# Normalizing the keys of a latent attention two heads at a time

## The chip, the cores and the metric

The kernel runs on one core of a Trainium2 chip. The metric is the time of one execution on the device in microseconds (us), given as the median of several runs. The engines are PE (TensorE, matmuls), DVE (VectorE), ACT (ScalarE), POOL (GpSimd) and SP (SyncE, which issues all DMAs here). Every engine runs its own list of instructions strictly in order; they meet only in semaphores.

## What is computed

The kernel computes four transformer layers on 512 tokens (and 256 context tokens, 768 in all, in its first layers). The first is an even layer with latent attention beside a gated linear attention (GLA). The change concerns the keys of the latent attention:

```python
kv = jnp.dot(rms_norm(kv_lat, kv_norm), w_ukv).reshape(bsz, n, A_HEADS, A_NOPE + A_V)
k = jnp.concatenate(
    [kv[..., :A_NOPE], jnp.broadcast_to(k_rope[:, :, None, :], (bsz, n, A_HEADS, A_ROPE))], axis=-1)
q = rms_norm(q, q_gain)
k = rms_norm(k, k_gain)
```

There are 8 heads; a key has 64 rows of its own (A_NOPE) and 32 position rows (A_ROPE) that all heads share. The root mean square of a head's key is taken over all 96, so that each head scales the shared position rows by its own factor. The rotary embedding then turns the position rows of queries and keys.

## The kernel before

Features lie on partitions and tokens on the free axis, 768 columns wide. A class `Latent` does the stage between GLA and attention. Each list is written out by hand, one method for each engine: `pe`, `act`, `dve`, `pool`, `sync`. The stage goes through 20 groups n of rows that are normalized alike: n = 0 to 3 are the GLA outputs, 4 to 11 the query heads, 12 to 19 the key heads. For each of them:

- `square` (ACT) squares the rows into SQ[n % 2];
- `sums` (PE) adds the squares over the partitions with a matmul by ones, into PSUM, and spreads the sum over all rows;
- `factor` (ACT) makes the factor from it with a logarithm and an exponential, into RS[n % 2];
- `normed` (DVE) multiplies the rows by gain and factor in one instruction.

The ACT list goes `factor(4 + h)`, `square(6 + h)` for h = 0 to 15, so that the squares are two groups ahead of the factors. Keys are projected by `k_tile` (PE), one tile p for heads 2p and 2p + 1, to 128 partitions of PSUM; DVE multiplies them by RKV, the factor of the latent's own norm, with one instruction for each head (line 1649), into rows 0 to 63 of that head's KH. The shared position rows are scaled by their gain (KR), turned on POOL (lines 1607 to 1611), and copied by one broadcast DMA into rows 64 to 95 of all eight KH (line 1601); `normed` then scales all 96 rows of a head. Queries are turned after `normed`: SP swaps halves by DMA (`swap`), POOL multiplies by the cosine (line 1616), DVE by the sine and adds (`roped`, lines 1628 and 1631). Other instructions that the prediction needs: `q_ropes` (DVE, line 1659), `q_pair` (ACT, 1565), `value` (PE, 1422) with `value_out` (ACT, 1574).

The attention after it, `att_mla`, works in steps: `scores` (PE, line 2198), `maxima` (DVE, 2305), `exps` (ACT, 2269), transposes (PE, 2211), values. PE issues `scores(0)` and three value projections in `first_values`; then every one of PE, ACT and DVE passes `Latent.wait`, which holds it until all keys and queries are done. `scores(1)` writes the same PSUM banks as `scores(0)`, and so waits for the exponentials of step 0, head by head.

Of the kernel before, what the change touches and what calls it, by code (L numbers as in the profile page):

```python
# [77 lines left out]
def program(nc, tokens, cond, weights, vec, con, gate_w, rpb, late, lam_in, out):  # L78
    ctx = ExitStack()
    with ctx:  # L80
# [1227 lines left out]
        class Latent:  # L1308


            def __init__(self):
                self.SQ = view(TMP, 2, N)
                self.RS = view(TMP + 1536, 2, N)
                self.T1 = view(TMP + 3072, 2, L)[64:96, :, :]
                self.SW = view(TMP + 4096, 4, L)[64:96, :, :]
                self.KR = SB[64:96, TMP + 6144:TMP + 6144 + N]
                self.KW = SB[64:96, TMP + 6912:TMP + 6912 + L]
                self.KT = SB[64:96, TMP + 7424:TMP + 7424 + L]
                self.SQL = PROJ[:, GK:GK + 2, :]
                self.SUMQ = PROJ[:, GQ, :]  # L1320
                self.SUMKV = PROJ[:, GQ + 1, :]
                self.RKV = PROJ[:, ROW, :]
                self.RC = STAT[:, 57:63]
                self.QL = PROJ[:, QLAT:QLAT + 6, :]
                self.KVL = PROJ[:, KVLAT:KVLAT + 2, :]
                self.uq, self.ukv = FIRST_TILE["uq"], FIRST_TILE["ukv"]
# [4 lines left out]
            def head(self, n):  # L1331

                if n < 4:
                    return OT[:, n, :], 128, vec_("gla_norm", n)
                if n < 12:
                    return QH[:, n - 4, :], 96, vec_("q_gain", 0, 96)
                return KH[:, n - 12, :], 96, vec_("k_gain", 0, 96)

# [25 lines left out]
            def k_tile(self, pe, p):  # L1364
# [3 lines left out]
                if p < 2:  # L1368
                    pe.wait_ge(sem("lat_gain"), 8)
                    pe.wait_ge(sem("q_out"), 6 + 2 * p)  # L1370
                else:
                    pe.wait_ge(sem("k_out"), 2 * p - 2)
                for c in range(2):
# [16 lines left out]
            def sums(self, pe, n):  # L1390
# [12 lines left out]
                for b, lo, hi in halves(N):  # L1403
                    last = pe.matmul(PS[0:parts, self.sum_bank(n) + b, 0:hi - lo], ONES[0:deep, 0:parts], self.SQ[0:deep, n % 2, lo:hi],
                                     start=True, stop=True)
                last.then_inc(sem("hd_summed"), 1)
# [5 lines left out]
            def value(self, pe, b):  # L1412
                t = self.ukv + 2
                if b == 0:
                    pe.wait_ge(sem(f"w_ready{t % SLOTS}"), (t // SLOTS + 1) * 16)
                    pe.wait_ge(sem("hd_log"), 19)
                if b == 2:
                    pe.wait_ge(sem("hd_log"), 20)
                if b >= 4:
# [6 lines left out]
            def pe(self, pe):  # L1426
# [19 lines left out]
                last.then_inc(sem("lat_summed"), 1)  # L1446
                for h in range(16):
                    if h in (1, 2, 4):
                        self.q_tile(pe, {1: 3, 2: 4, 4: 5}[h])
                    if h in (5, 7, 9, 11):  # L1450
                        self.k_tile(pe, (h - 5) // 2)
                    self.sums(pe, 4 + h)

            def first_values(self, pe, att):

                pe.wait_ge(sem("k_out"), 8)
                pe.wait_ge(sem("hd_done"), 4)
                pe.wait_ge(sem("hd_normed"), 14)
                att.scores(pe, 0)
                for b in range(3):  # L1460
# [36 lines left out]
            def square(self, act, n):  # L1497
# [6 lines left out]
                elif n >= 12:  # L1504
                    act.wait_ge(sem("k_out"), n - 11)
                    if n < 14:
                        act.activation(self.SQ[64:96, n % 2, :], PROJ[64:96, GLR, :], ACT.Square)
                    x, parts = x[0:64], 64
                act.activation(self.SQ[0:parts, n % 2, :], x, ACT.Square).then_inc(sem("hd_squared"), 1)

            def factor(self, act, n):
                _, parts, _ = self.head(n)
                rs = self.RS[0:parts, n % 2, :]
                act.wait_ge(sem("hd_summed"), n + 1)
                if n >= 2:
                    act.wait_ge(sem("hd_normed"), n - 1)
# [4 lines left out]
                else:  # L1521
                    eps, scale, unit = EPSV[0:parts, 7:8], 1.0 / parts / UNIT_K, EPSV[0:parts, 10:11]
                act.activation(rs, self.wide(self.sum_bank(n), parts), ACT.Ln, bias=eps, scale=scale).then_inc(sem("hd_log"), 1)
# [3 lines left out]
            def act(self, act):  # L1527
                act.preload_act_table_set("natural_log_exp_and_others")
                act.wait_ge(sem("gla_out"), 12)
                act.activation(self.KR, PROJ[64:96, GLR, :], ACT.Identity, bias=NIL[64:96], scale=vec_("k_rope_gain")[64:96])\  # L1530
                   .then_inc(sem("lat_rows"), 1)
                self.square(act, 0)
                self.square(act, 1)
# [19 lines left out]
                act.activation(self.RC, self.RC, ACT.Exp, bias=EPSV[:, 8:9], scale=-0.5).then_inc(sem("kv_factor"), 1)  # L1553
                for h in range(16):
                    if h in (2, 4):
                        self.q_pair(act, 1 + h // 2)
                    self.factor(act, 4 + h)
                    if h < 14:
                        self.square(act, 6 + h)
# [26 lines left out]
            def sync(self, sp):  # L1586
# [3 lines left out]
                for h in range(8):  # L1590
# [6 lines left out]
                    if h == 0:  # L1597
                        sp.wait_ge(sem("krope_turned"), 3)
                        sp.wait_ge(sem("gla_gated"), 1)
                        sp.wait_ge(sem("lat_summed"), 2)  # L1600
                        sp.dma_start(KH[64:96, :, :], self.KR.unsqueeze(1).broadcast_to([32, 8, N])).then_inc(sem("krope_moved"), 16)

            def pool(self, g):
# [8 lines left out]
                for h in range(8):  # L1612
                    g.wait_ge(sem("hd_normed"), 4 + h + 1)
                    if h >= 2:
                        g.wait_ge(sem("hd_done"), 2 * h - 2)
                    g.tensor_tensor(self.T1[:, h % 2, :], QH[64:96, h, 0:L], mla[0], ALU.mult).then_inc(sem("hd_cos"), 1)

            def normed(self, v, n):
                x, parts, gain = self.head(n)
                v.wait_ge(sem("hd_rs"), n + 1)  # L1620
                if n == 12:
                    v.wait_ge(sem("krope_moved"), 80)
                v.scalar_tensor_tensor(x, x, gain, self.RS[0:parts, n % 2, :], ALU.mult, ALU.mult).then_inc(sem("hd_normed"), 1)

            def roped(self, v, h):
# [7 lines left out]
            def dve(self, v):  # L1633
# [6 lines left out]
                v.tensor_tensor(z, OT[:, :, :], z, ALU.mult).then_inc(sem("gla_gated"), 1)  # L1640
                for h in range(16):
                    if h == 1:
                        self.q_ropes(v, 1)
                    if h in (6, 8, 10, 12):
                        p = (h - 6) // 2
                        self.k_projected(v, p)
                        v.wait_ge(sem("kv_factor"), 3)
                        for a in range(2):
                            v.tensor_tensor(KH[0:64, 2 * p + a, :], self.wide(self.bank(p), 128)[64 * a:64 * a + 64, :],
                                            self.RKV[64 * a:64 * a + 64, :], ALU.mult).then_inc(sem("k_out"), 1)  # L1650
                    self.normed(v, 4 + h)
                    if 2 <= h < 10:
                        self.roped(v, h - 2)

            def q_ropes(self, v, g):
# [5 lines left out]
            def wait(self, eng):  # L1661
                eng.wait_ge(sem("hd_done"), 16)
                eng.wait_ge(sem("hd_normed"), 20)


# [1818 lines left out]
```

## Time and profile before

| what | value |
|---|---|
| median of 3 runs | 2299.87 us (2299.77 to 2302.57) |
| the profiled execution, own time | 2301.47 us |
| its span, first to last instruction | 2299.7 us |
| PE busy | 2225.6 us, 97% |
| DVE busy | 1206.2 us, 52% |
| ACT busy | 1002.8 us, 44% |
| POOL busy | 367.0 us, 16% |

The stage that is changed lies between about 320 and 434 us of the span. A row of the timeline gives the start of an instruction (or of a run of alike ones, with xcount), how long it took, its engine, the line of the kernel, operation, output and input, and in square brackets how long the engine had been idle before it, and who released it. A chain row gives start, length and the instruction that the end of the execution depended on at that time.

### The profile page before, as it was taken

The numbers are of one execution on the slowest core, as the hardware profiler recorded it, in microseconds if no ns is written. First come the engines' busy times: TensorE is split into PE (matmuls) and PEld (weight loads), VectorE is DVE, ScalarE is ACT, GpSimd is POOL, SyncE is SP. The second block draws the span as 40 slices with busy tenths as digits, with TensorE's granted clock in tenths as the row PEclk, the third lists the DMA queues.
The fourth block names the chain that finished last, engine by engine and source line by source line (L and its number), as shares of the span: only waits on it lengthen the run. The fifth ranks groups of instructions, "written<-read, shape, count | busy, mean of one in ns | idle before, by whom it ended". The sixth has DMA issues, their size and how long they took to land.

```text
span 2299.7 us, 32205 instructions
## 1 busy us (share of the span) xinstructions
PE 2225.6 (97%) x12178; PEld 1748.7 (76%) x12178; DVE 1206.2 (52%) x1872; ACT 1002.8 (44%) x1681; POOL 367.0 (16%) x243
## 2 busy tenths in 40 slices
PE   6999999999999999999999999999999999999998
PEld 4898765567868887777866788888888667888886
DVE  6640554544452205744555476664555755766645
ACT  5431436644254425644255443342333764333423
POOL 1332001000333431030001200014300011000143
PEclk9999999999999999999999999999999999999999
DMA  7124231200231222134410333333344103333331
GB/s 309 50 69 152 100 140 22 107 1 1 65 124 60 80 67 84 43 99 131 130 43 20 92 92 99 93 91 100 92 134 127 33 28 92 98 94 91 96 97 46
DMA packets 59150, 200.87 MB, mean 87 GB/s; under 512 B 8139, under 2 KB 8651, under 8 KB 58764
## 3 DMA queue, kind: packets, MB, share of 16 engines
q1 hardware_dynamic: 59020, 199.08, 27.5%
q8 instruction: 88, 1.44, 0.2%
q14 instruction: 42, 0.34, 0.1%
HBM read 187.19 MB, written 2.10 MB: 82 GB/s over the span
## 4 chain that ended last, share of the span: by engine, by line
PE 88%; DVE 5%; ACT 5%; issue 2%; DMA 1%; POOL 0%; SPq 0%; DVEq 0%; ACTq 0%; POOLq 0%
PE PS L905 7%; PE PS L903 7%; PE PS L904 7%; PE PS L2198 5%; PE PS L2909 4%; PE PS L2907 4%; PE PS L2908 3%; PE PS L2225 3%; PE PS L2211 3%; PE PS L1865 3%; PE PS L1096 2%; PE PS L1098 2%; PE PS L1097 2%; PE PS L1360 2%; PE PS L1825 2%; PE PS L1238 2%
## 5 line engine op out<-in xcount | busy, mean ns | idle before, releaser
L903 PE MATMUL PS<-H_HI,W_SPLIT 128*128 128x512 f32 x672 | 265.7, 395 | 0.0
L905 PE MATMUL PS<-H_HI,W_SPLIT 128*128 128x512 f32 x672 | 265.2, 395 | 0.0
L904 PE MATMUL PS<-H_LO,W_SPLIT 128*128 128x512 f32 x672 | 264.8, 394 | 0.0
L511 POOL TENSOR_TENSOR W_SPLIT<-WT,W_SPLIT 128x1024 fp32r<-128x1024 f32 x43 | 104.6, 2434 | 612.8 <-ACT W_SPLIT L500 495.5
L477 ACT ACTIVATE W_SPLIT<-WT 128x1024 fp32r<-128x1024 f32 x80 | 84.8, 1060 | 267.3 <-PE PS L905 267.3
L3257 DVE TENSOR_TENSOR W_SPLIT<-WT,W_SPLIT 128x1024 fp32r<-128x1024 f32 x80 | 98.0, 1225 | 150.1 <-ACT W_SPLIT L477 150.0
L1304 POOL TENSOR_TENSOR OUT_HALF<-WT,OUT_HALF 128x512 fp32r<-128x512 f32 x48 | 71.3, 1487 | 608.3 <-ACT OUT_HALF L1262 608.3
L3243 DVE TENSOR_TENSOR G_LO<-SB,G_HI 128x512 fp32r<-128x512 f32 x43 | 100.4, 2335 | 109.0 <-ACT G_HI L3056 109.0
L904 PEld LDWEIGHTS PS<-H_LO,W_SPLIT 128*128 128x128 f32 x672 | 126.3, 188 | 30.2 <-issue 0.5
L903 PEld LDWEIGHTS PS<-H_HI,W_SPLIT 128*128 128x128 f32 x672 | 126.3, 188 | 29.7 <-issue 0.5
L905 PEld LDWEIGHTS PS<-H_HI,W_SPLIT 128*128 128x128 f32 x672 | 126.4, 188 | 29.5
L2909 PE MATMUL PS<-G_HI,W_SPLIT 128*128 128x512 f32 x344 | 135.3, 393 | 0.0
L2907 PE MATMUL PS<-G_HI,W_SPLIT 128*128 128x512 f32 x344 | 134.8, 392 | 0.1
L2908 PE MATMUL PS<-G_LO,W_SPLIT 128*128 128x512 f32 x344 | 134.3, 390 | 0.0
L2316 DVE CUSTOM_DVE_ANT_0 SB<-PS,SB 128x512 f32<-128x512 f32 (+3 forms) x160 | 78.7, 527 | 68.9 <-PE PS L2198 66.0
L1171 DVE TENSOR_TENSOR W_SPLIT<-WT,W_SPLIT 128x1024 fp32r<-128x1024 f32 x42 | 51.5, 1226 | 114.5 <-ACT W_SPLIT L1133 114.5
L2073 POOL TENSOR_TENSOR W_HALF<-WT,W_HALF 128x512 fp32r<-128x512 f32 x60 | 82.4, 1375 | 164.5 <-ACT W_HALF L1902 164.5
L1133 ACT ACTIVATE W_SPLIT<-WT 128x1024 fp32r<-128x1024 f32 x42 | 44.5, 1060 | 145.9 <-PE PS L1098 98.4
L2211 PEld LDWEIGHTS PS<-SB 128*128 128x128 f32 x640 | 71.1, 142 | 45.7 <-issue 35.0
L3054 ACT ACTIVATE W_SPLIT<-WT 128x1024 fp32r<-128x1024 f32 x39 | 41.4, 1061 | 142.7 <-PE PS L2909 142.7
L2211 PE MATMUL PS<-SB 128*128 128x128 f32 x640 | 91.9, 281 | 8.2 <-ACT SB L2278 6.4
L2278 ACT ACTIVATE SB<-PS 128x512 f32<-128x512 f32 x88 | 49.2, 577 | 107.8 <-PE PS L2211 107.4
(405 smaller groups left out, 5460.8 us busy)
## 6 DMA issues: line engine op xcount, KB each, us to landing
WT<-weights SPq DMA_DIRECT2D x313, 512.0 KB, 3.6
SB<-SB SPq DMA_DIRECT2D x128, 64.0 KB
SB<-weights SPq DMA_DIRECT2D x13, 512.0 KB, 12.9
XT<-tokens SPq DMA_DIRECT2D x8, 768.0 KB, 9.8
SB<-rpb SPq DMA_DIRECT2D x8, 384.0 KB, 3.9
HT<-rpb SPq DMA_DIRECT2D x8, 384.0 KB, 3.7
out<-HT SPq DMA_DIRECT2D x4, 512.0 KB, 2.7
SB<-late SPq DMA_DIRECT2D x1, 1280.0 KB
```

The source lines that it names most:

```text
L477: act.activation(W_SPLIT[:, s % 2, 0, :], W[:, slot, :], ACT.Copy).then_inc(sem("w_hi"), 1)
L511: g.tensor_tensor(w[:, 1, :], W[:, (g0 + t) % SLOTS, :], w[:, 0, :].bitcast(F32), ALU.subtract).then_inc(sem("w_lo"), 1)
L903: pe.matmul(PS[:, s, :], hi, H_HI[:, c, :], start=(c == 0), stop=False)
L904: pe.matmul(PS[:, s, :], hi, H_LO[:, c, :], start=False, stop=False)
L905: last = pe.matmul(PS[:, s, :], lo, H_HI[:, c, :], start=False, stop=(c == KC - 1))
L2198: last = pe.matmul(PS[p:p + qe - qb, self.bank(s, a) + at // 512, at % 512:at % 512 + e - b], self.q_of(pair, a)[:, qb:qe], self.k_of(pair ...
L2211: last = pe.transpose(PS[:, 4 + k % 2, (b - b0) * 128:(b - b0) * 128 + 128], self.p(s, b // nb)[:, (b % nb) * 128:(b % nb) * 128 + 128], I ...
L2907: pe.matmul(PS[:, n, :], hi, ghi, start=first, stop=False)
L2908: pe.matmul(PS[:, n, :], hi, glo, start=False, stop=False)
L2909: last = pe.matmul(PS[:, n, :], lo, ghi, start=False, stop=(u == FC - 1))
L3243: v.tensor_tensor(lo, G[:, t, :], hi.bitcast(F32), ALU.subtract).then_inc(sem("g_lo"), 1)
L3257: v.tensor_tensor(W_SPLIT[:, s % 2, 1, :], W[:, slot, :], W_SPLIT[:, s % 2, 0, :].bitcast(F32), ALU.subtract)\
```

## The change

Key heads are taken in pairs. Group n = 12 + p now is a pair p = 0 to 3, so there are 16 groups instead of 20.

- DVE multiplies a projected pair by RKV in one instruction on 128 partitions, into a new buffer KN[p % 2] (`keys_out`); `keys_normed` then writes each head's 64 rows to KH, scaled by gain and factor.
- ACT squares, takes the logarithm and the exponential once for a pair. The squares of the position rows are made once for all (KR_SQ).
- PE adds a pair's squares with a block matrix of ones (`pair`), and the position rows' squares with a second accumulating matmul of 32 rows.
- The position rows reach KH by POOL: for each head one multiplication of KR by the head's factor, since a pair's factors lie on rows 0 to 63 and 64 to 127, POOL reads KR where it is or a copy of it on rows 0 to 31 (KR_LOW). That copy is made by one DMA in place of the broadcast.
- The lists of DVE and PE are put in another order, and the waits are renumbered.

```diff
@@ Latent.__init__, head
+                self.KR_LOW = SB[0:32, TMP + 6144:TMP + 6144 + N]
+                self.KR_SQ = SB[64:96, TMP + 7936:TMP + 7936 + N]
+                self.KN = PROJ[:, QLAT + 4:QLAT + 6, :]
-                return KH[:, n - 12, :], 96, vec_("k_gain", 0, 96)
+                return self.KN[:, n % 2, :], 128, vec_("k_gain")
@@ k_tile, sums, pe, first_values
-                    pe.wait_ge(sem("k_out"), 2 * p - 2)
+                    pe.wait_ge(sem("k_out"), p - 1)
+                    if n < 12:
+                        last = pe.matmul(dst, ONES[0:deep, 0:parts], self.SQ[0:deep, n % 2, lo:hi], start=True, stop=True)
+                    else:
+                        pe.matmul(dst, pair, self.SQ[:, n % 2, lo:hi], start=True, stop=False)
+                        last = pe.matmul(dst, ONES[64:96, 0:128], self.KR_SQ[:, lo:hi], start=False, stop=True)
-                for h in range(16):
+                for h in range(12):
                     if h in (1, 2, 4):
                         self.q_tile(pe, {1: 3, 2: 4, 4: 5}[h])
-                    if h in (5, 7, 9, 11):
-                        self.k_tile(pe, (h - 5) // 2)
+                    if h in (5, 7, 8, 9):
+                        self.k_tile(pe, {5: 0, 7: 1, 8: 2, 9: 3}[h])
                     self.sums(pe, 4 + h)
-                pe.wait_ge(sem("k_out"), 8)
+                pe.wait_ge(sem("k_out"), 4)
                 pe.wait_ge(sem("hd_done"), 4)
                 pe.wait_ge(sem("hd_normed"), 14)
+                pe.wait_ge(sem("krope_turned"), 5)
@@ square, factor, act
                     act.wait_ge(sem("k_out"), n - 11)
-                    if n < 14:
-                        act.activation(self.SQ[64:96, n % 2, :], PROJ[64:96, GLR, :], ACT.Square)
-                    x, parts = x[0:64], 64
-                if n >= 2:
+                if n >= 14:
+                    act.wait_ge(sem("hd_normed"), 2 * n - 14)
+                    act.wait_ge(sem("krope_turned"), 3 + 2 * (n - 13))
+                elif n >= 2:
                     act.wait_ge(sem("hd_normed"), n - 1)
+                act.activation(self.KR_SQ, PROJ[64:96, GLR, :], ACT.Square)
-                for h in range(16):
+                for h in range(12):
                     if h in (2, 4):
                         self.q_pair(act, 1 + h // 2)
                     self.factor(act, 4 + h)
-                    if h < 14:
+                    if h < 10:
                         self.square(act, 6 + h)
@@ sync, pool
                         sp.wait_ge(sem("krope_turned"), 3)
-                        sp.wait_ge(sem("gla_gated"), 1)
-                        sp.wait_ge(sem("lat_summed"), 2)
-                        sp.dma_start(KH[64:96, :, :], self.KR.unsqueeze(1).broadcast_to([32, 8, N])).then_inc(sem("krope_moved"), 16)
+                        sp.dma_start(self.KR_LOW, self.KR).then_inc(sem("krope_moved"), 16)
+                g.wait_ge(sem("krope_moved"), 80)
+                g.wait_ge(sem("gla_gated"), 1)
+                for p in range(4):
+                    g.wait_ge(sem("hd_rs"), 13 + p)
+                    for a in range(2):
+                        rows = (self.KR_LOW, self.KR)[a]
+                        g.tensor_tensor(KH[64:96, 2 * p + a, :], rows, self.RS[64 * a:64 * a + 32, p % 2, :], ALU.mult)\
+                         .then_inc(sem("krope_turned"), 1)
@@ dve, wait
+            def keys_normed(self, v, p):
+                x, _, gain = self.head(12 + p)
+                v.wait_ge(sem("hd_rs"), 13 + p)
+                for a in range(2):
+                    rows = slice(64 * a, 64 * a + 64)
+                    v.scalar_tensor_tensor(KH[0:64, 2 * p + a, :], x[rows], gain[rows], self.RS[rows, p % 2, :], ALU.mult, ALU.mult)\
+                     .then_inc(sem("hd_normed"), 1)
+            def keys_out(self, v, p):
+                self.k_projected(v, p)
+                v.wait_ge(sem("kv_factor"), 3)
+                v.wait_ge(sem("tile_used"), self.uq + 6)
+                if p >= 2:
+                    v.wait_ge(sem("hd_normed"), 12 + 2 * p - 2)
+                    v.wait_ge(sem("hd_squared"), 12 + p - 1)
+                v.tensor_tensor(self.KN[:, p % 2, :], self.wide(self.bank(p), 128), self.RKV, ALU.mult).then_inc(sem("k_out"), 1)
-                for h in range(16):
+                for h in range(8):
...
+                    if h == 6:
+                        self.keys_out(v, 0)
                     self.normed(v, 4 + h)
-                    if 2 <= h < 10:
+                    if h >= 2:
                         self.roped(v, h - 2)
+                self.keys_out(v, 1)
+                self.roped(v, 6)
+                self.keys_normed(v, 0)
+                self.keys_out(v, 2)
+                self.roped(v, 7)
+                self.keys_normed(v, 1)
+                self.keys_out(v, 3)
+                self.keys_normed(v, 2)
+                self.keys_normed(v, 3)
                 eng.wait_ge(sem("hd_normed"), 20)
+                eng.wait_ge(sem("krope_turned"), 11)
```

## Rows read from the trace of the kernel before

**Rows 1.** The page: its span and its chain by engine.

```profile
span 2299.7 us, 32205 instructions
...
PE 88%; DVE 5%; ACT 5%; issue 2%; DMA 1%; POOL 0%; SPq 0%; DVEq 0%; ACTq 0%; POOLq 0%
```

**Rows 2.** The chain that ended last, stretch 318 to 500 us.

```profile
416.48 8.10 PE PS L1404 x12
424.58 3.89 PE PS L2198 x8
428.47 5.15 PE PS L1422 x12
433.62 2.58 PE PS L2198 x8
```

**Rows 3.** Timeline of ACT, 318 to 470 us.

```profile
333.72 0.90 ACT L1523 ACTIVATE SB<-PS,SB 128x768 f32<-128x768 f32 x1 [5.81 <-PE PS L1404]
...
395.65 0.93 ACT L1525 ACTIVATE SB<-SB 96x768 f32<-96x768 f32 x1
...
419.06 0.90 ACT L1523 ACTIVATE SB<-PS,SB 96x768 f32<-96x768 f32 x1
419.99 0.93 ACT L1525 ACTIVATE SB<-SB 96x768 f32<-96x768 f32 x1
420.83 0.83 ACT L1509 ACTIVATE SB<-SB 64x768 f32<-64x768 f32 x1
...
425.55 0.93 ACT L1525 ACTIVATE SB<-SB 96x768 f32<-96x768 f32 x1
428.82 0.90 ACT L2269 ACTIVATE SB<-PS,SB 128x768 f32<-128x768 f32 x1 [2.34 <-DVE SB L2305]
```

**Rows 4.** Timeline of DVE, 318 to 470 us.

```profile
394.13 1.27 DVE L1623 SCALAR_TENSOR_TENSOR HT<-HT,SB 96x768 f32<-96x768 f32 x1 [0.99 <-ACT SB L1525]
...
396.93 1.94 DVE L1649 TENSOR_TENSOR SB<-PS,SB 64x768 f32<-64x768 f32 x2
...
401.46 1.01 DVE L1623 SCALAR_TENSOR_TENSOR HT<-HT,SB 96x768 f32<-96x768 f32 x1
402.50 1.67 DVE L1628 TENSOR_TENSOR SB<-SB 32x512 f32<-32x512 f32 x1
404.27 0.68 DVE L1631 TENSOR_TENSOR HT<-SB 32x512 f32<-32x512 f32 x1
...
427.75 1.82 DVE L2305 TENSOR_REDUCE SB<-PS 128x1 f32<-128x768 f32 x2 [0.22 <-PE PS L2198]
```

**Rows 5.** Timeline of POOL, 318 to 470 us.

```profile
337.11 1.48 POOL L1609 TENSOR_TENSOR SB<-SB 32x512 f32<-32x512 f32 x1 [9.40 <-DMA SB<-SB]
...
393.29 1.30 POOL L1616 TENSOR_TENSOR SB<-HT,SB 32x512 f32<-32x512 f32 x1 [5.53 <-DVE HT L1631]
397.05 1.25 POOL L1616 TENSOR_TENSOR SB<-HT,SB 32x512 f32<-32x512 f32 x1 [2.46 <-DVE HT L1631]
401.57 2.06 POOL L1616 TENSOR_TENSOR SB<-HT,SB 32x512 f32<-32x512 f32 x1 [3.27 <-DVE HT L1631]
```

**Rows 6.** POOL's lines: duration min/median/max in ns, first and last start.

```profile
L511 POOL TENSOR_TENSOR W_SPLIT<-WT,W_SPLIT x43: 2422/2429/2591, 1536.0 to 2271.5; 128x1024 fp32r<-128x1024 f32 x43
L1616 POOL TENSOR_TENSOR SB<-HT,SB x8: 1253/1282/2057, 363.7 to 405.1; 32x512 f32<-32x512 f32 x8
```

**Rows 7.** Windows: length, busy PE, PEld, DVE, ACT, POOL, granted clock, DMA.

```profile
397.40:399.70 2.30, 0.00 (x0) 0.00 (x0) 2.24 (x3) 1.71 (x3) 0.90 (x1) 1.00 0.10 19
399.70:402.50 2.80, 2.78 (x5) 1.41 (x6) 2.60 (x4) 2.73 (x4) 0.93 (x1) 0.52 0.06 12
...
422.00:424.40 2.40, 2.40 (x5) 1.02 (x5) 0.63 (x1) 1.71 (x2) 0.00 (x0) 0.50 0.00 0
```

**Rows 8.** Timeline of PE, 318 to 470 us.

```profile
395.91 1.45 PE L1404 MATMUL PS<-SB 97*96 97x512 f32 x4
```

**Rows 9.** Timeline of SP, 318 to 470 us.

```profile
332.79 2.77 SPq L1581 DMA_DIRECT2D SB<-SB  x4
```

More of the change, by code:

```diff
@@ L1403, in sums @@
                 for b, lo, hi in halves(N):
-                    last = pe.matmul(PS[0:parts, self.sum_bank(n) + b, 0:hi - lo], ONES[0:deep, 0:parts], self.SQ[0:deep, n % 2, lo:hi],
-                                     start=True, stop=True)
+                    dst = PS[0:parts, self.sum_bank(n) + b, 0:hi - lo]
+                    if n < 12:
[3 more added lines that the diff above has]
+                        last = pe.matmul(dst, ONES[64:96, 0:128], self.KR_SQ[:, lo:hi], start=False, stop=True)
                 last.then_inc(sem("hd_summed"), 1)
@@ L1415, in value @@
                     pe.wait_ge(sem(f"w_ready{t % SLOTS}"), (t // SLOTS + 1) * 16)
-                    pe.wait_ge(sem("hd_log"), 19)
+                    pe.wait_ge(sem("hd_log"), 15)
                 if b == 2:
-                    pe.wait_ge(sem("hd_log"), 20)
+                    pe.wait_ge(sem("hd_log"), 16)
                 if b >= 4:
@@ L1521, in factor @@
                 else:
-                    eps, scale, unit = EPSV[0:parts, 7:8], 1.0 / parts / UNIT_K, EPSV[0:parts, 10:11]
+                    eps, scale, unit = EPSV[0:parts, 7:8], 1.0 / 96 / UNIT_K, EPSV[0:parts, 10:11]
                 act.activation(rs, self.wide(self.sum_bank(n), parts), ACT.Ln, bias=eps, scale=scale).then_inc(sem("hd_log"), 1)
@@ L1620, in normed @@
                 v.wait_ge(sem("hd_rs"), n + 1)
-                if n == 12:
-                    v.wait_ge(sem("krope_moved"), 80)
                 v.scalar_tensor_tensor(x, x, gain, self.RS[0:parts, n % 2, :], ALU.mult, ALU.mult).then_inc(sem("hd_normed"), 1)
+            def keys_normed(self, v, p):
[13 more added lines that the diff above has]
+                v.tensor_tensor(self.KN[:, p % 2, :], self.wide(self.bank(p), 128), self.RKV, ALU.mult).then_inc(sem("k_out"), 1)
             def roped(self, v, h):
@@ L1640, in dve @@
                 v.tensor_tensor(z, OT[:, :, :], z, ALU.mult).then_inc(sem("gla_gated"), 1)
-                for h in range(16):
+                for h in range(8):
                     if h == 1:
                         self.q_ropes(v, 1)
[L1644 to L1650, printed above, removed]
+                    if h == 6:
+                        self.keys_out(v, 0)
                     self.normed(v, 4 + h)
-                    if 2 <= h < 10:
+                    if h >= 2:
                         self.roped(v, h - 2)
+                self.keys_out(v, 1)
[7 more added lines that the diff above has]
+                self.keys_normed(v, 3)
             def q_ropes(self, v, g):
@@ L3437 @@
     put("q_gain", a["ev_q_gain"])
-    put("k_gain", np.concatenate([a["ev_k_gain"].reshape(-1)[0:64], np.ones(32, np.float32)]))
+    put("k_gain", np.tile(a["ev_k_gain"].reshape(-1)[0:64], 2))
     put("k_rope_gain", a["ev_k_gain"])
```

## The prediction

> **What bounds the kernel now.** I read the page first. PE makes up 88% of the chain of waits, so a change to ACT, DVE and POOL pays only where PE waits for them [rows 1]. Then the chain over the stage: up to the query heads it is nearly all matmuls, from about 392 us on it goes through ACT and DVE until three key sums, `scores(0)`, the values and `scores(1)` end it on PE [rows 2]. So what the change can win lies between 397 and 434 us. PE needs of these 37 us what its matmuls take, the rest is waiting. Last the timelines of ACT, DVE and POOL there: key heads go through ACT, which takes Ln 0.90, Exp 0.93 and Square 0.83 for each in unbroken order, so a pair of heads costs some 5.3 us of ACT [rows 3]. The squares stand two groups ahead, so DVE's work for one head runs beside ACT's for the next. The last factor is ready at 426.5 (425.55 + 0.93) and the last `normed` adds 1.0, so that `Latent.wait` opens at 427.5, while `scores(1)` starts only at 433.6, since PE first issues `scores(0)` and the values [rows 2, 3]. The gate thus has room: after it come DVE's maxima (the exponentials start 1.07 after the maxima's start) and 0.9 for the first exponential, and 427.5 + 2.1 is 4 us ahead of PE [rows 3, 4]. That room matters below.
>
> **What each part costs.** *PE.* A sum of two halves takes 1.45 as shown, some 1.3 of it its own (the next run of matmuls starts before it ends) [rows 8]; the depth of a matmul is not in the rows as a cost. Four pair sums with twice the matmuls are 4 x 2.6 = 10.4 against 8 x 1.3 = 10.4: nothing. *ACT* loses 8 x 2.66 + 2 x 0.83 = 22.9 and gets 4 x 2.66 + 0.83 (KR_SQ) = 11.5, 11 us less [rows 3]. KR_SQ stands before the first squares; ACT idles 5.81 us soon after, waiting for PE, so it costs nothing (0.8 if that cover were gone) [rows 3]. *DVE* loses four of its eight multiplications by RKV, each 0.97 [rows 4]: 3.9 less. The scaling stays eight instructions of 1.01 each. *SP* keeps one DMA in that place, smaller, and sheds two waits; the swaps queue behind it as before. A swap lands some 4.3 us after its first issue (332.79 to 337.11) [rows 5, 9], and in the new order each of the last two has over 6 us. *POOL* gets eight multiplications of 32 x 768, which the trace does not have. 512 columns take 1.25 to 1.30 undisturbed, 1024 take 2.43, the one on 32 partitions and the other on 128 [rows 5, 6]; 768 lie midway, 1.85. Bounds: 1.25 below, 2.43 above, the last if reading rows 0 to 31 and writing rows 64 to 95 costs something; no row has that. I take 1.85, as columns are what the rows vary with. The Trainium skill (GPSIMD Engine Reference, 3.1 Elementwise) gives 4497 ns for a two-input operation of 2048 columns, an estimate of 1.69 for 768, and its 4.1 Engine selection advises VectorE for such work; with 1.69 the gate below would open 1.0 earlier and the forecast would fall by about 0.3.
>
> **POOL and DVE shut each other out.** At 401.46 DVE's `normed` runs 1.01; POOL's multiplication starts at 401.57 and takes 2.06 instead of 1.25, ending 1.16 after `normed`; DVE's next product starts at 402.50 and takes 1.67 instead of 0.68, ending 0.54 after POOL [rows 4, 5]. At 394.13 a `normed` takes 1.27, since POOL was busy from 393.29 on [rows 4, 5]. So of two such instructions the second starts in earnest some 0.12 before the end of the first, and they take turns. The multiplications from PSUM at 396.93 and POOL's at 397.05 did not touch each other [rows 4, 5]. The new waits of `factor` 14 and 15 for POOL's multiplications are met: they ask for those of two pairs before (413.3, when `factor` 14 is due at 420.7), and so is that of `first_values`. In the new order every `keys_normed` meets a POOL multiplication that the same factor releases.
>
> **The new order, instruction by instruction.** Up to 396.9 nothing differs. DVE: `keys_out(0)` 396.9 to 397.9, query group 10 to 398.9, `roped(4)` to 400.5, group 11 (its factor ends at 400.6 on ACT, since ACT's previous Exp ends at 396.6 [rows 3], the pair's square runs 398.0 to 398.8, and Ln and Exp follow), `roped(5)`, stretched by POOL's cosine, to 404.2; `keys_out(1)` to 405.2. ACT: the second pair's square stands ahead of the first pair's factor in its list, so that factor, whose sum PE has ready at 403.2 (`k_tile(2)` 398.0, then the sum), waits for 405.3 + 0.8 and ends at 407.9.
>
> From here a ring closes. `factor` 13 stands behind `square` 14, which needs `keys_out(2)`, which stands on DVE behind both `keys_normed(0)`, which need factor 12. So a pair's round is: first `keys_normed` 1.05; POOL's first 1.85, in which DVE's second is shut out; that second 1.0; `keys_out` 0.96 (POOL's second multiplication runs beside it); square 0.85; Ln and Exp 1.85; with 0.24 off for the two overlaps, 7.3. The old list took 5.56 for two heads (419.99 to 425.55) [rows 3]. Factors: 407.9, 415.2, 422.55. `square` 15 ends at 420.8, and the last sum starts.
>
> Its speed is the clock's. After 2.3 us without a matmul (397.4 to 399.7) the granted clock was 0.52 of full, the lower of the two levels (1.2 GHz), for 2.8 us; and at 422.0 to 424.4 it still was 0.50, after a thin stretch, so that twelve matmuls took 8.10 and `scores(0)` 3.9 where `scores(1)` took 2.6 [rows 2, 7]. In the new order PE stands still for some 2 to 4.7 us before 420.8, so I take the lower level: last sum 5.2 to 426.0, `scores(0)` 3.9, values 5.15, end 435.1. (At full clock it would be 431.1.)
>
> DVE and POOL from 422.55: `keys_normed` 423.6, POOL 425.3, `keys_normed` 426.2, POOL 427.95; the last factor is there at 427.9 (426.0 + 1.85), and the same again: 428.9, 430.65, 431.55, 433.3. `Latent.wait` now also wants all of POOL's, so it opens at 433.3 instead of 427.5: 5.8 later, of which the room takes most. Maxima from 433.35, first exponential 434.4 to 435.3: `scores(1)` starts at 435.4 where PE alone would be ready at 435.1; its second head waits for the second exponential until 436.3, so that it ends at 438.5. Before it was 433.62 + 2.58 = 436.2 [rows 2]. **Sum: 2.3 us later.** What follows is PE's and ACT's chain as before, which hands the shift on; I see no wait for a DMA behind it that would take it back.
>
> The profiled execution took 2301.47, span 2299.7, 1.6 above the median of 2299.87. 2301.47 + 2.3 = 2303.8 for a like execution, and on the median 2299.87 + 2.3, rounded, **2302.2**. A measurement of this kernel tells some 0.2% (4.6 us) from no change, so this counts as none.
>
> **Rivals.** *A, the forecast* (0.60). Its own range comes from the clock and POOL's price: the gate's time holds 6 times the price (twice in the ring, four times at the end). At 1.25 the gate opens at 429.7, and PE (last sum from 419.6, lower level) is ready at 433.9, 0.3 later than before; at 2.1 the gate is 1.5 later than mine, the shift 3.8; a lower clock that lasts through `scores(0)` (5.2 instead of 3.9) makes PE ready at 436.4, a shift of 2.8. So 2300.1 to 2303.7.
>
> *B, POOL does not stand in DVE's way* (0.15): its multiplications run beside `keys_normed`. Then a round is 5.6 rather than 7.3, square 15 ends at 417.5, and the gate is open at 425.7. At full clock PE is done with the values at 428.0 (417.6 + 2.6 + 2.6 + 5.15), 5.6 earlier than before, and the first exponential is there; at the lower clock at 431.9, 1.7 earlier: 2294.3 to 2298.2, the second the likelier, since PE stands still before 417.6 too. The undisturbed 397.05 speaks for it, had it not a PSUM input beside it; 394.13 and 401.57 speak against it [rows 4, 5]. The Trainium skill (SBUF — State Buffer, Who interferes with whom) has the same exclusion for DVE instructions with two SBUF inputs, the whole instruction long. This trace agrees: 2.06 and 1.67 us instead of 1.25 and 0.68.
>
> *C, slower* (0.20): POOL's price is the upper bound, 2.43, through the rows it moves between. The ring and the end hold it six times, 6 x 0.58 = 3.5 on the gate, which then has no room left: `scores(1)` 3.5 later still, a shift of 5.8, so 2305.7. It decides from a price of about 2.25 on (2.3 + 6 x 0.4 = 4.7). The same is reached if POOL wins the turn at each factor: then both `keys_normed` wait behind POOL, a round is 9.1 instead of 7.3 and the gate opens 3.7 later, 2305.9. Against that: at 401.46 DVE was 0.11 ahead of POOL, when both had waited for what ended just before [rows 4, 5].
>
> *D, more than that is won* (0.05): ACT's 11 us come through, which the ring rules out.
>
> **How the numbers follow.** Faster by over 0.2% (under 2295.3) needs D at its best or B at full clock: 0.06. Slower by over 0.2% (over 2304.5) needs C, 0.20, less its mild half, plus A's tail: 0.17. The rest, 0.77, is within 0.2%. For 8 in 10 the range reaches from just below B's likelier end, 2297.8, to just above C, 2306.0; it leaves out B at full clock, D, and prices above C's.
>
> **What would show it.** The chain should run, from 405 us on, through ACT 1509, 1523, 1525, DVE's `keys_normed`, POOL's new line and `keys_out`, in rounds of 7.3 us. DVE's second `keys_normed` of each pair should show about 2.6 instead of 1.0, POOL's multiplications 1.85 alone and up to 2.7 in the turn. The last POOL multiplication should end at about 433, `scores(1)` start at about 435.4, ACT stand idle 3 to 5 us before squares 14 and 15, and the clock be low in the last sum. B is right if the `keys_normed` keep 1.0; C if POOL's new line is over 2.2 undisturbed or stands ahead of `keys_normed`. I am wrong altogether if `scores(1)` starts before 431.

## The result and the profile after

The changed kernel takes 2307.11 us (median of 19 runs, 2305.02 to 2313.11), the one before beside it 2300.71 (19 runs, 2297.24 to 2304.02): a ratio of 1.0028, 95% interval 1.0021 to 1.0034. It is 6.4 us slower; the forecast was 2302.2, its range ended at 2306.0. It came out near rival C: POOL took the first turn in three of the four pairs, the second of C's two ways.

The profiled executions differ by more than that, 2309.3 against 2299.7 us of span: that of the changed kernel took 2311.05 us, among the longest of its 19, and 1.2 us of the difference lie ahead of the first `keys_out` and 2.5 behind the stage. So two stretches inside the stage are used from here on, both from DVE's first multiplication of a projected key (line 1649 before, `keys_out` after): to the start of `scores(1)`, which the expectations use, and to the start of `scores(2)`, by which PE has also paid for what it met on the way. Before they are 433.46 - 396.93 = 36.5 and 443.03 - 396.93 = 46.1 us; after, 440.53 - 398.13 = 42.4 and 450.11 - 398.13 = 52.0. The stage thus costs 5.9 us more, nearly the whole loss. Each length is read from one trace; the one kernel that was profiled twice (e6 and e12 below) gave 34.2 and 42.5 both times.

The timeline of DVE after, where [rows 4] stood; line 1653 is `keys_out`, 1643 `keys_normed`, 2340 the maxima:

```profile
398.13 0.96 DVE L1653 TENSOR_TENSOR SB<-PS,SB 128x768 f32<-128x768 f32 x1
...
409.10 3.49 DVE L1643 SCALAR_TENSOR_TENSOR SB<-SB 64x768 f32<-64x768 f32 x2 [0.96 <-ACT SB L1533]
...
416.50 2.65 DVE L1643 SCALAR_TENSOR_TENSOR SB<-SB 64x768 f32<-64x768 f32 x1 [0.91 <-ACT SB L1533]
...
416.50 5.13 DVE L1643 SCALAR_TENSOR_TENSOR SB<-SB 64x768 f32<-64x768 f32 x2 [0.91 <-ACT SB L1533]
421.86 0.96 DVE L1653 TENSOR_TENSOR SB<-PS,SB 128x768 f32<-128x768 f32 x1 [0.23 <-DVE SB L1643]
425.54 5.13 DVE L1643 SCALAR_TENSOR_TENSOR SB<-SB 64x768 f32<-64x768 f32 x2 [2.73 <-ACT SB L1533]
432.12 5.13 DVE L1643 SCALAR_TENSOR_TENSOR SB<-SB 64x768 f32<-64x768 f32 x2 [1.45 <-ACT SB L1533]
437.35 1.82 DVE L2340 TENSOR_REDUCE SB<-PS 128x1 f32<-128x768 f32 x2
```

And of POOL, where [rows 5] stood; line 1630 multiplies the position rows:

```profile
409.24 2.54 POOL L1630 TENSOR_TENSOR SB<-SB 32x768 f32<-32x768 f32 x1 [2.43 <-ACT SB L1533]
...
416.55 4.27 POOL L1630 TENSOR_TENSOR SB<-SB 32x768 f32<-32x768 f32 x2 [2.29 <-ACT SB L1533]
418.42 2.40 POOL L1630 TENSOR_TENSOR SB<-SB 32x768 f32<-32x768 f32 x1
```

All eight of them together, as in [rows 6]:

```profile
L1630 POOL TENSOR_TENSOR SB<-SB x8: 1793/2402/2538, 409.2 to 434.0; 32x768 f32<-32x768 f32 x8
```

In the first pair DVE starts 0.14 us ahead of POOL (409.10, 409.24) and has the first turn: its two instructions take 3.49, POOL's first is stretched to 2.54. In the other three DVE starts 0.05 ahead (416.50, 416.55) and loses: POOL's first is undisturbed (1.79 us, the shortest of the eight; the next starts 1.87 after it), and both of DVE's are stretched, to 5.13. The price of POOL, 1.85 in the forecast, was right to 0.06; the turn was not. The factors of the four pairs end at 409.1, 416.5, 425.5 and 432.1: the first round of the ring takes 7.4 us (7.3 forecast), the second 9.04 (9.1 in rival C). There is no third: `keys_out` of the last pair stands ahead of the third pair's `keys_normed`, so that from there on the factor waits for PE's last sum. ACT waits ahead of the squares of pairs three and four for `keys_out`:

```profile
413.87 0.84 ACT L1514 ACTIVATE SB<-SB 128x768 f32<-128x768 f32 x1 [4.80 <-DVE SB L1653]
422.91 0.84 ACT L1514 ACTIVATE SB<-SB 128x768 f32<-128x768 f32 x1 [6.44 <-DVE SB L1653]
```

The timeline of PE; line 1411 adds the pair's squares, 1412 those of the position rows, 2233 is `scores`, 1429 the values:

```profile
423.81 2.08 PE L1411 MATMUL PS<-SB 128*128 128x512 f32 x2 [2.74 <-ACT SB L1514]
425.81 2.07 PE L1412 MATMUL PS<-SB 32*128 32x512 f32 x2
427.81 1.22 PE L1411 MATMUL PS<-SB 128*128 128x256 f32 x2
428.97 1.22 PE L1412 MATMUL PS<-SB 32*128 32x256 f32 x2
430.12 5.43 PE L2233 MATMUL PS<-SB,HT 96*128 96x256 f32 x8
435.38 5.32 PE L1429 MATMUL PS<-WT,SB 128*128 128x512 f32 x12
440.53 2.74 PE L2233 MATMUL PS<-SB,HT 96*128 96x256 f32 x8
```

Windows from the third pair's sum on, columns as in [rows 7]:

```profile
414.70:416.70 2.00, 1.93 (x3) 0.43 (x3) 0.98 (x3) 1.74 (x3) 0.15 (x1) 0.54 0.00 0
421.00:423.80 2.80, 0.07 (x1) 0.00 (x0) 1.59 (x2) 0.89 (x2) 0.00 (x0) 0.50 0.00 0
424.00:430.00 6.00, 6.00 (x8) 1.80 (x8) 4.42 (x2) 1.48 (x2) 4.20 (x2) 0.50 0.00 0
432.00:435.40 3.40, 3.40 (x6) 1.35 (x5) 3.24 (x2) 0.09 (x1) 3.16 (x2) 0.51 0.00 0
435.40:440.50 5.10, 5.10 (x13) 2.26 (x12) 3.68 (x3) 2.08 (x5) 1.04 (x1) 1.00 0.00 0
```

The last sum takes 6.3 us (423.8 to 430.1) and `scores(0)` 5.3, both at the lower of the clock's two levels; the values behind them run at the full one, and `scores(1)` follows them without a wait. So PE, and not the gate (`Latent.wait`), ends the stretch. PE stood still for 2.74 us before the last sum because the last square came late. The clock was low before that: it is 0.54 from 414.7 on, at the third pair's sum, ahead of which PE had waited 2.33 us.

### The profile page after: what moved, and what is told of

It reads as the page before. It is cut to its first block, busy times and chain, and to the rows that moved or that the text cites. A ratio compares the mean times of both kernels' runs of the same rounds, so it can differ in the third digit from the quotient of the medians.

```text
span 2309.3 us, 32189 instructions
## 1 busy us (share of the span) xinstructions
PE 2231.8 (97%) x12178; PEld 1747.9 (76%) x12178; DVE 1214.2 (53%) x1868; ACT 991.7 (43%) x1668; POOL 385.4 (17%) x251
## 4 chain that ended last, share of the span: by engine, by line
PE 88%; DVE 5%; ACT 4%; issue 2%; DMA 0%; POOL 0%; SPq 0%; DVEq 0%; ACTq 0%; POOLq 0%
PE PS L905 7%; PE PS L903 7%; PE PS L904 7%; PE PS L2233 5%; PE PS L2942 4%; PE PS L2944 4%; PE PS L2943 3%; PE PS L2260 3%; PE PS L1900 3%; PE PS L2246 3%; PE PS L1096 2%; PE PS L1098 2%; PE PS L1097 2%; PE PS L1363 2%; PE PS L1860 2%; PE PS L1238 2%
```

## The experiments

Each ran beside the kernel before on the same chip; lengths are of the two stretches, in us.

| run | to scores(1) | to scores(2) | time | before | ratio, 95% interval |
|---|---|---|---|---|---|
| before | 36.5 | 46.1 | | | |
| changed | 42.4 | 52.0 | 2307.11 | 2300.71 | 1.0028 (1.0021 to 1.0034) |
| e1_turn | 38.9 | 48.4 | 2305.76 | 2301.16 | 1.0025 (1.0015 to 1.0034) |
| e2_small | 38.4 | 48.0 | 2304.85 | 2301.16 | 1.0018 (1.0009 to 1.0028) |
| e3_warm | 39.8 | 52.6 | 2307.44 | 2301.16 | 1.0029 (1.0017 to 1.0040) |
| e4_four | 34.6 | 47.1 | 2302.90 | 2301.16 | 1.0008 (0.9998 to 1.0017) |
| e5_dve | 34.2 | 46.9 | 2302.29 | 2302.65 | 1.0002 (0.9993 to 1.0011) |
| e6_value | 34.2 | 42.5 | 2299.50 | 2302.65 | 0.9986 (0.9977 to 0.9995) |
| e7_pool_alone | 39.6 | 49.6 | 2305.87 | 2302.65 | 1.0015 (1.0006 to 1.0024) |
| e8_order | 37.7 | 45.6 | 2304.58 | 2300.97 | 1.0016 (1.0007 to 1.0025) |
| e9_lag | 40.2 | 50.0 | 2304.98 | 2300.97 | 1.0018 (1.0009 to 1.0027) |
| e10_turn_warm | 36.5 | 46.6 | 2300.85 | 2300.97 | 1.0000 (0.9991 to 1.0009) |
| e11_early_warm | 32.4 | 42.2 | 2298.72 | 2301.96 | 0.9982 (0.9973 to 0.9991) |
| e12_again | 34.2 | 42.5 | 2300.16 | 2301.96 | 0.9990 (0.9981 to 0.9999) |

With four values ahead of `scores(1)` (e6, e8, e10 to e12) 1.7 us of matmuls has moved from the second stretch's tail to ahead of `scores(1)`, so for these the second column is the one to compare.

**The turn.** e9_lag adds two waits, long met, to POOL for each pair:

```diff
                 for p in range(4):
+                    g.wait_ge(sem("krope_moved"), 80)
+                    g.wait_ge(sem("gla_gated"), 1)
                     g.wait_ge(sem("hd_rs"), 13 + p)
```

> The changed kernel, with nothing but two waits more on POOL for each pair, both long met (those that it has for the first pair anyway). Theory (with three waits POOL starts some 0.14 us after ACT's factor and loses the turn to DVE, with one it starts 0.05 after DVE and still wins it): DVE goes first in all four pairs, as in the first; rounds of 7.4 us each instead of 7.4 and 9.05, the last pair's square 1.65 us earlier, and the stretch to scores(1) 40.7 instead of 42.4 us. Rival (what differs between the first pair and the others is something else, such as what DVE did before): POOL still wins in pairs two to four, 42.4 us.

DVE's timeline of this run:

```profile
410.61 3.49 DVE L1645 SCALAR_TENSOR_TENSOR SB<-SB 64x768 f32<-64x768 f32 x2 [0.95 <-ACT SB L1533]
...
418.01 3.49 DVE L1645 SCALAR_TENSOR_TENSOR SB<-SB 64x768 f32<-64x768 f32 x2 [0.91 <-ACT SB L1533]
...
425.41 3.48 DVE L1645 SCALAR_TENSOR_TENSOR SB<-SB 64x768 f32<-64x768 f32 x2 [2.73 <-ACT SB L1533]
```

and one row of POOL's:

```profile
418.14 5.02 POOL L1632 TENSOR_TENSOR SB<-SB 32x768 f32<-32x768 f32 x2 [2.38 <-ACT SB L1533]
```

POOL's pairs start at 410.75, 418.14, 425.55 and 432.12, 0.13 to 0.14 after DVE. All pairs now look like the first; the rounds are 7.4 and 7.4, the stretch 40.2 against 40.7 expected. This is the order that the forecast assumed, so what the turn cost on this stretch is 42.4 - 40.2 = 2.2 us: the last sum starts 24.04 us after the first `keys_out` instead of 25.68, and `scores(0)` takes 4.72 instead of 5.26, since the clock is back up before its end (0.56 over 430.0 to 434.7). The times, 1.0018 and 1.0028, have intervals that overlap; the reading rests on the trace.

e1_turn instead lets POOL wait for DVE's first `keys_normed` of the pair:

```diff
                     for a in range(2):
+                        if a == 0:
+                            g.wait_ge(sem("hd_normed"), 13 + 2 * p)
```

> The first POOL multiplication of each pair waits for DVE's first keys_normed, so DVE has the turn in all four pairs. Measure: from the start of the first keys_out to the start of scores(1), 42.4 us in the changed kernel and 36.5 from the first multiplication by RKV in the one before. Theory (the order of the turn costs some 1.7 us in the second round of the ring): the second round falls from 9.05 to about 7.45, the square of the last pair ends 1.5 us earlier, and with the last sum, scores(0) and the values behind it unchanged the stretch is 40.9. Rival (POOL and DVE exclude each other, and who goes first makes no difference): 42.4.

On the stretch it gave more than expected, 38.9 instead of 40.9; the time, 1.0025, stays near that of the changed kernel (more on this at the end of the section). DVE's timeline:

```profile
408.67 2.06 DVE L1645 SCALAR_TENSOR_TENSOR SB<-SB 64x768 f32<-64x768 f32 x2 [0.96 <-ACT SB L1533]
...
415.20 2.06 DVE L1645 SCALAR_TENSOR_TENSOR SB<-SB 64x768 f32<-64x768 f32 x2
...
421.17 2.06 DVE L1645 SCALAR_TENSOR_TENSOR SB<-SB 64x768 f32<-64x768 f32 x2 [2.73 <-ACT SB L1533]
```

POOL's first starts at 409.85, when DVE's second has already started (409.72), so DVE does both undisturbed and POOL comes after. From one pair's `keys_normed` to the next it now is 6.5 and 6.0 us. So this run takes more out of the ring than the turn that the forecast had in mind: POOL's first multiplication, too, is behind both of DVE's.

**POOL out of the way.** e2_small lets POOL multiply 16 of 768 columns:

```diff
-                        g.tensor_tensor(KH[64:96, 2 * p + a, :], rows, self.RS[64 * a:64 * a + 32, p % 2, :], ALU.mult)\
+                        g.tensor_tensor(KH[64:96, 2 * p + a, 0:16], rows[:, 0:16], self.RS[64 * a:64 * a + 32, p % 2, 0:16], ALU.mult)\
```

> POOL multiplies 16 columns instead of 768, so the position rows of the keys stay mostly unscaled; all waits stay. Theory (POOL stands in DVE's way twice in a round): each round falls to about 5.7 us, the last pair's square ends 5.1 us earlier, and the stretch is about 37.3 us if PE's low clock stays as it is. Rival (the low clock of PE and the order of the lists cost it, not POOL): 41 to 42.4.

The rounds are 6.0 us, the stretch 38.4, 1.1 longer than expected but far from the rival's 41. With next to nothing left of POOL's work, the stage still takes 1.9 us more than before: the ring of 6.0 us a pair against 5.56 [rows 3], and the low clock behind it.

e7_pool_alone puts POOL's part alone into the kernel before:

```diff
+                if n >= 14:
+                    act.wait_ge(sem("krope_turned"), 3 + n - 13)
...
-                        sp.dma_start(KH[64:96, :, :], self.KR.unsqueeze(1).broadcast_to([32, 8, N])).then_inc(sem("krope_moved"), 16)
...
+                for k in range(8):
+                    g.wait_ge(sem("hd_rs"), 13 + k)
+                    g.tensor_tensor(KH[64:96, k, :], self.KR, self.RS[64:96, k % 2, :], ALU.mult).then_inc(sem("krope_turned"), 1)
...
+                if n >= 12:
+                    x, parts, gain = x[0:64], 64, gain[0:64]
```

> The kernel before, single heads, with one part of the change alone: no broadcast of the position rows; POOL multiplies them by each head's factor, DVE's normed takes 64 rows, and Latent.wait asks for POOL too. Theory (POOL's turn costs much only inside the ring): with two heads in flight a head takes 1.87 + 0.9 = 2.8 us of turns, about what ACT takes for it, and the gate opens some 2 us later, which the 4 us of room take: the stretch from the first multiplication by RKV to scores(1) is 36.5 to 37.5 us, the time within 0.1% of the kernel before. Rival (every turn adds its own 0.9 to 1.9 us): 43 us or more.

39.6 lies between the two: the theory that POOL hurts only inside the ring falls, and so does its rival. POOL's part alone, without pairs, costs 3.1 us on the stretch and 3.2 in time. DVE's timeline; line 1633 is the sine product of `roped`, 1654 the multiplication by RKV, and 1621 is POOL's multiplication:

```profile
411.11 2.19 DVE L1633 TENSOR_TENSOR SB<-SB 32x512 f32<-32x512 f32 x1
413.40 0.68 DVE L1636 TENSOR_TENSOR HT<-SB 32x512 f32<-32x512 f32 x1
414.12 2.44 DVE L1628 SCALAR_TENSOR_TENSOR SB<-SB 64x768 f32<-64x768 f32 x1
...
418.09 1.94 DVE L1654 TENSOR_TENSOR SB<-PS,SB 64x768 f32<-64x768 f32 x2
```

```profile
410.95 1.80 POOL L1621 TENSOR_TENSOR SB<-SB 32x768 f32<-32x768 f32 x1 [0.69 <-ACT SB L1528]
413.44 2.31 POOL L1621 TENSOR_TENSOR SB<-SB 32x768 f32<-32x768 f32 x1 [0.69 <-ACT SB L1528]
```

POOL stops `roped` and `normed` alike, and the third pair's multiplication by RKV, which squares wait for, starts 19.0 us after the first (399.09) instead of 15.1 (412.06 before).

**PE's clock.** e3_warm keeps PE busy with idle matmuls (`sums`, ahead of the wait for the square):

```diff
+                if n >= 14:
+                    pe.wait_ge(sem("hd_log"), n - 1)
+                    for _ in range(3 if n == 14 else 6):
+                        pe.matmul(PS[:, self.sum_bank(n), :], pair, self.KVL[:, 0, 0:L], start=True, stop=True)
                 pe.wait_ge(sem("hd_squared"), n + 1)
```

> PE runs idle matmuls into the bank of the next sum (3 before the third pair's sum, 6 before the last pair's), which the sum then overwrites; nothing else changes. Theory (the low clock of the last sum and of scores(0) costs PE some 5.7 us, of which the gate of Latent.wait takes back about half): granted clock near 1 from 414 us on, last sum 3.3 instead of 6.3 us, scores(0) 2.6 instead of 5.3, stretch 39.7 us, bound by the gate. Rival (the gate sets the end anyway): 42.4 us with PE waiting longer.

PE's timeline around the gate, and a window behind it:

```profile
426.54 2.85 PE L2237 MATMUL PS<-SB,HT 96*128 96x256 f32 x8
429.22 5.31 PE L1433 MATMUL PS<-WT,SB 128*128 128x512 f32 x12
437.32 5.43 PE L2237 MATMUL PS<-SB,HT 96*128 96x256 f32 x8 [2.78 <-ACT SB L2308]
```

```profile
437.40:442.50 5.10, 4.98 (x8) 2.27 (x9) 0.96 (x1) 2.67 (x5) 0.00 (x0) 0.55 0.00 0
```

39.8, as expected, and no gain in time: PE now waits 2.78 us for the gate, and `scores(1)` runs at the low clock, 5.43 us. The loss was moved by one wait.

e10_turn_warm joins e1_turn with idle matmuls (1 and 3) and lets `first_values` do four values instead of three.

> The changed kernel with POOL behind DVE's keys_normed (as in the first run of this study), idle matmuls on PE in its two waits (1 and 3), and the fourth value projection moved up. Theory (what is left of the loss when the turn is settled is the low clock of PE): clock near 1 up to the values, last sum 3.3, scores(0) 2.6 us, PE done with four values some 1.5 us ahead of the first exponential; stretch to scores(1) 34.5 to 35.5 us against 38.9 with the turn alone and 36.5 in the kernel before; time 1 to 3 us below the kernel before. Rival (the low clock is only moved, as with idle matmuls alone): time not below the kernel before.

The stretch to `scores(1)`, 36.5, missed the 34.5 to 35.5, since in the last pair POOL still has work left from the third and the maxima start only at 432.9; the time is that of the kernel before, 1.0000. So with POOL behind DVE's scaling and PE's waits filled the loss is gone, though there is no gain. The run joins three edits, and what each is worth in it was not taken apart; nor does any run move the fourth value in the kernel before, where PE has no wait ahead of `scores(1)` that it could fill.

**The ring opened.** e4_four gives KN four buffers and takes `keys_out` ahead of the `keys_normed` that it stood behind:

```diff
-                self.KN = PROJ[:, QLAT + 4:QLAT + 6, :]
+                self.KN = PROJ[:, QLAT + 2:QLAT + 6, :]
...
                 self.keys_out(v, 1)
+                self.keys_out(v, 2)
                 self.roped(v, 6)
                 self.keys_normed(v, 0)
-                self.keys_out(v, 2)
+                self.keys_out(v, 3)
                 self.roped(v, 7)
                 self.keys_normed(v, 1)
-                self.keys_out(v, 3)
                 self.keys_normed(v, 2)
```

> Four buffers KN instead of two, and keys_out of the third and fourth pair stand on DVE ahead of the keys_normed that they stood behind: the ring is opened, POOL's work and the turn stay. Theory (the ring, not the amount of work, sets the rounds): factors no longer wait for the keys_normed of the pair before; DVE and POOL taking turns (5.7 us a pair) become the bound, Latent.wait opens some 6.5 us earlier and the stretch is about 34.8 us. Rival (DVE and POOL taking turns are the bound in the ring as well): 40 us or more.

34.6, as expected (34.8): the ring set the rounds. But PE waits 5.69 us for the gate and `scores(1)` takes 5.46, so that to `scores(2)` the stage is still 1.0 longer than before, and the time level.

e5_dve adds to it that DVE and not POOL scales the position rows, that DVE's list takes each projected pair earlier (its lines are left out below), and that PE does the pair's sum ahead of the next `k_tile`:

```diff
-                    if h in (5, 7, 8, 9):
-                        self.k_tile(pe, {5: 0, 7: 1, 8: 2, 9: 3}[h])
+                    if h in (5, 7, 9, 10):
+                        self.k_tile(pe, {5: 0, 7: 1, 9: 2, 10: 3}[h])
...
+                    v.tensor_tensor(KH[64:96, 2 * p + a, :], rows, self.RS[64 * a:64 * a + 32, p % 2, :], ALU.mult)\
+                     .then_inc(sem("krope_turned"), 1)
```

> Four buffers KN as in the run before; the position rows are scaled by DVE (eight multiplications of 32 x 768) and not by POOL, and each projected pair is taken out of PSUM as soon as PE has it. Theory (the ring, and POOL and DVE taking turns, cost what pairing wins on ACT): DVE needs some 28 us from the first keys_out on, so Latent.wait opens after about 29 us, and the stretch to scores(1) is about 30.5 us against 36.5 before and 42.4 in the changed kernel; the time is 4 to 6 us below the kernel before, less what a low clock after PE's wait for the gate takes. Rival (pairing itself, with its doubled sums on PE, is what costs): stretch 36 us or more, time not below the kernel before.

34.2 instead of 30.5, time level. e6_value moves the fourth value projection up, as e10 does, and e12_again is e6 once more:

> The same, and the fourth value projection moves up into the wait of PE for the gate (first_values does four instead of three, late_values two). Theory (a wait of PE costs twice, once itself and once in the low clock behind it): scores(1) starts no earlier, but the clock stays up or falls for less long and 1.7 us of matmuls are done in the wait: 1.5 to 3 us below the run before, 6 to 8 below the kernel before. Rival (PE's wait is covered by nothing that follows): 1 us or less below the run before.

> The version with four buffers, position rows on DVE and four early value projections once more, unchanged, beside the run above on the same chip: stretch 34.2 us, time some 3 us (0.14%) below the kernel before if the first measurement holds, level with it if not.

2299.50 and 2300.16 in two measurements, 0.14% and 0.10% below the kernel before, both intervals below 1. e6 expected 1.5 to 3 us below e5 and found 2.8; of the 6 to 8 below the kernel before there are 3.2. e12 expected some 3 and found 1.8. What e5 missed can be read in PE's timeline of e6:

```profile
399.75 1.13 PE L1411 MATMUL PS<-SB 128*128 128x512 f32 x2 [1.51 <-ACT SB L1514]
400.81 1.61 PE L1412 MATMUL PS<-SB 32*128 32x512 f32 x2
402.35 1.22 PE L1411 MATMUL PS<-SB 128*128 128x256 f32 x2
403.50 1.22 PE L1412 MATMUL PS<-SB 32*128 32x256 f32 x2
404.65 4.56 PE L1379 MATMUL PS<-SB,WT 128*128 128x512 f32 x8
```

The new order of sum and projection makes PE wait 1.51 us; the clock then is 0.66 and 0.60 in the 9 us that follow (399.8 to 404.6, 404.6 to 409.0), and the projections come late for DVE. Two ways out were tried, the old order again (e8_order) and two idle matmuls in that wait (e11_early_warm).

> The version with four buffers, position rows on DVE and four early value projections, with one change on PE: each of the last two key projections stands ahead of a sum whose square is not there yet, as in the changed kernel, and not behind it. Theory (the 1.5 us in which PE waited for the first pair's square put it on the low clock for some 9 us, and the late projections made DVE wait 1.9 us): the clock stays near 1 from 399 to 412 us, DVE's wait for the fourth pair's projection goes, Latent.wait opens 2 to 3 us earlier, the stretch from the first keys_out to scores(1) is 31.5 us instead of 34.2, and the time 2 us or more below the version before it. Rival (DVE's own work is the bound): 33.5 us or more, time the same.

> The version with four buffers, position rows on DVE and four early value projections, with two idle matmuls on PE in its 1.5 us wait ahead of the first pair's sum; all orders stay as they were. Theory (that wait put PE on the low clock from 400 to 409 us and cost it some 4 us there, which made DVE wait 1.9 us for the last projection): clock near 1 throughout, the first pair's sum 3.3 instead of 4.9 us, the stretch from the first keys_out to scores(1) 31.5 instead of 34.2 us, time 2 us or more below the same version without them. Rival (DVE's order and work bind, not PE): stretch 33.5 us or more, time the same.

PE's timeline of e8:

```profile
412.43 1.13 PE L1411 MATMUL PS<-SB 128*128 128x512 f32 x2 [2.00 <-ACT SB L1514]
413.48 1.51 PE L1412 MATMUL PS<-SB 32*128 32x512 f32 x2
```

and of e11:

```profile
400.92 1.08 PE L1415 MATMUL PS<-SB 128*128 128x512 f32 x2
401.93 1.12 PE L1416 MATMUL PS<-SB 32*128 32x512 f32 x2
402.98 0.70 PE L1415 MATMUL PS<-SB 128*128 128x256 f32 x2
403.61 0.69 PE L1416 MATMUL PS<-SB 32*128 32x256 f32 x2
404.23 2.85 PE L1379 MATMUL PS<-SB,WT 128*128 128x512 f32 x8
```

e8 missed: with the old order PE waits 2.00 us later on, for the third pair's square, and from 417.0 to 423.5 the clock is 0.50. In e11 the clock is 1.00 from 397 to 430 and the stretch 32.4 against 31.5 expected, but PE now waits 1.24 us for the first exponential, and `scores(1)` takes 4.25 where e6 has 3.21: to `scores(2)` only 0.3 of the 1.8 us is left. 2298.72 us is 0.18% below the kernel before and the fastest here; the 2 us below the same version beside it (2300.16) that were expected are 1.4, and the intervals overlap.

The times follow the stretch to `scores(2)` to about 1 us in the changed kernel, e3 to e7 and e9 to e11, and to 2 in e12. In e1, e2 and e8 they are 2 to 4 us longer than that stretch would make them, for e1 and e8 beyond the interval. In e8 the profiled execution (2302.01) is the shortest of its eleven, whose median is 2304.58, so its trace may not show what most of them do. No run was made to explain the rest; this stays open.

## Why the prediction was wrong

- **The step that failed** is that DVE, which started 0.11 ahead of POOL at 401.46 [rows 4, 5], would take the first turn at each factor. It did so in the first pair alone. A single wait on POOL's instruction made it start 0.05 after DVE and win; with three waits (first pair, or all in e9) it starts 0.14 after and loses. Rival C named this way and priced it: a round of 9.1 (9.04 measured), 2305.9 (2307.11). I gave it less than C's 0.20, on one row, of an instruction with other waits. That C's time came so near is in part luck: C let the gate hold `scores(1)` and opened it 3.7 us later than the forecast; it opened 2.7 later, and `scores(1)` waited for PE, through the sums of the next point.
- **Two terms too small.** The last sum was put at 5.2 and took 6.3; `scores(0)` was put at 3.9 and took 5.3, all of it at the low clock (the 5.2 that the forecast kept for the edge of its range). That is 2.5 us on PE. Even with the right turn (e9), where the two take 6.3 and 4.7, the stretch was 40.2 instead of the forecast's 435.4 - 396.9 = 38.5. Four pair sums as "nothing" was wrong too: at full clock one takes 3.3 (400.92 to 404.23 in e11), not 2.6.
- **A side sum:** with the lower price of 1.69 that it also looked at, the forecast would have fallen by about 1.0 and not by 0.3, since the ring and the second exponential come earlier too. Nothing else rests on it.
- **Right:** the ring and what closes it (first round 7.4 against 7.3; opened, e4 gains 7.8 on the stretch to `scores(1)`), POOL's price (1.79 against 1.85; 1.80 in e7), the exclusion and that reads from PSUM escape it (`keys_out` stays 0.96), that ACT's 11 us come to nothing: ACT waits 4.7 to 6.4 us before the squares of pairs two to four.
- **Right in part:** the gate opens at 437.3, which is 39.1 after the first `keys_out`, against 36.4 forecast; PE, not the gate, ended the stretch.

## What to carry to other kernels

Fewer instructions on an engine that waits buy nothing by themselves; here pairing halved ACT's work and lengthened the loop of waits through DVE, POOL and ACT, since a list in program order put the next pair's start behind this pair's end. Work moved to POOL does not run beside DVE's when both read two operands from SBUF, as in all these runs, and here a start of 0.14 us later instead of 0.05 changed who went first: give one of them a wait that fixes the order. Where PE waits on such a loop, allow for the low clock in the matmuls behind the wait (6.3 us instead of 3.3 for a sum here), and look for other matmuls to put into the wait (e6 gained 4.4 us over e5 on the stretch to `scores(2)` by one value projection moved up).

## What the runs showed of the hardware

- Where one factor released both, a start 0.04 to 0.05 us earlier did not win DVE the turn (three pairs of the changed kernel, and three heads of e7, as at 421.77 and 421.81), and a start 0.13 to 0.14 earlier did (its first pair, and all four of e9). A DVE instruction that follows another at once (409.72 after 409.68 in e1) kept POOL out, which had been released at the same moment and started at 409.85.
- Where PE's clock fell, PE had waited shortly before, but the length of that wait does not settle it. After 2.38 (e5), 2.78 (e3) and 5.69 us (e4) `scores(1)` ran at 0.50 to 0.55 of full clock; after 1.24 (e11), 1.51 (e6), 1.73 (e10) and 2.00 us (e8) PE's first matmuls ran at 1.00, and those that followed at about 0.50. After 1.22 us in the changed kernel (its wait before 406.43) and 0.67 us in e6 (before `scores(1)`) the clock stayed at 1.00. After a wait of 0.90 us, ahead of the third pair's sum, it fell in e1 and stayed up in e2; first and third part of that sum, e1 first (1.22 us for the third at the lower level), then e2 (0.70 at the upper):

```profile
412.91 1.13 PE L1411 MATMUL PS<-SB 128*128 128x512 f32 x2 [0.90 <-ACT SB L1514]
415.21 1.22 PE L1411 MATMUL PS<-SB 128*128 128x256 f32 x2
```

```profile
413.42 1.12 PE L1411 MATMUL PS<-SB 128*128 128x512 f32 x2 [0.90 <-ACT SB L1514]
415.53 0.70 PE L1411 MATMUL PS<-SB 128*128 128x256 f32 x2
```

- The low stretches lasted from some 3 us (e11, from 433.3 on) to some 20 us (changed kernel, 414.7 to 435.4, with a wait inside). Filling a wait in one place moved the low clock to the next wait (2.78 us, and 5.43 for `scores(1)`, in e3; 1.24 and 4.25 in e11).
- Sums in which a matmul 128 deep and one 32 deep alternate took 3.3 us at full clock, against 1.3 for half as many of one kind in the kernel before. Why is not shown.
